# A two-layer encoder trunk on eight cores: what is loaded first, and which early weight chunks the odd cores skip

## The edit

The plain DMAs now carry four chunks only: 0 and 1 alone, 2 and 3 as one. Chunks 4 to 9 become pairs too. SyncE's queue loads x, identity, gain columns, chunk 0 and the row numbers (already integers, so that the conversion on GpSimd goes), then chunks 1, 2 and 3, the bias rows, and x_ext last. The broadcast biases (`load_preset`) wait until ScalarE has split 4 chunks, and `token_sum` until it has split 12. Slots 4 to 17 are to be cleared: ScalarE clears 4 and 5, VectorE 6 to 8, GpSimd 9 to 14, and 15 to 17 between its pair loads. The first pair waits for ScalarE's two clears and the row numbers, and no longer for chunk 6.

```diff
-FIRST = 10
-PAIRS_AFTER = 6
-PRESETS_AT = 8
-CLEAR_LATER = 14
+FIRST = 4
+PRESETS_AFTER = 4
+ACT_CLEARS = range(4, 6)
+DVE_CLEARS = range(6, 9)
+POOL_CLEARS = range(9, 15)
...
-            for n in range(FIRST):
-                if n == EXT_AT:
-                    sp.dma_start(x_ext[:], a["x_ext"]).then_inc(x_in[1], DONE)
-                if n == AHEAD:
-                    sp.dma_start(pair_at[:], a["pair_at"]).then_inc(pair_at_in, DONE)
-                    sp.dma_start(bias_rows[:], a["bias_rows"]).then_inc(bias_rows_in, DONE)
-                    sp.dma_start(token_sum[:], a["token_sum"]).then_inc(token_sum_in, DONE)
-                if n == PRESETS_AT:
-                    load_preset(PRESET)
-                sp.dma_start(raw[:, n, :], a["stream"][n]).then_inc(raw_in[n], DONE)
-            for g in range(PRESET + 1, V_GROUPS):
+            sp.dma_start(raw[:, 0, :], a["stream"][:, 0:D]).then_inc(raw_in[0], DONE)
+            sp.dma_start(pair_row[:], a["pair_at"]).then_inc(pair_row_in, DONE)
+            sp.dma_start(raw[:, 1, :], a["stream"][:, D:2 * D]).then_inc(raw_in[1], DONE)
+            sp.dma_start(raw[:, 2:4, :]..., a["stream"][:, 2 * D:4 * D]).then_inc(raw_in[2], DONE)
+            sp.dma_start(bias_rows[:], a["bias_rows"]).then_inc(bias_rows_in, DONE)
+            sp.dma_start(x_ext[:], a["x_ext"]).then_inc(x_in[1], DONE)
+            sp.wait_ge(hi_done, PRESETS_AFTER)
+            for g in range(PRESET, V_GROUPS):
                 load_preset(g)
...
             sp.wait_ge(hi_done, LOADS_AFTER)
+            sp.dma_start(token_sum[:], a["token_sum"]).then_inc(token_sum_in, DONE)
...
+                elif n in ACT_CLEARS:
+                    pool.wait_ge(act_cleared, len(ACT_CLEARS))
+                elif n in DVE_CLEARS:
+                    pool.wait_ge(dve_cleared, n + 2 - DVE_CLEARS[0] if n + 1 in DVE_CLEARS else len(DVE_CLEARS))
+                    if n + 1 in POOL_CLEARS:
+                        pool.wait_ge(pool_cleared, 1)
+                else:
+                    if n > POOL_CLEARS[0] and n + 1 not in POOL_CLEARS:
+                        for m in range(n, n + 2):
+                            if m not in POOL_CLEARS:
+                                clear(m)
+                    pool.wait_ge(pool_cleared, n + 2 - POOL_CLEARS[0])
...
-            pool.memset(tail[:], 0.0).then_inc(tail_set, 1)
-            for n in range(FIRST, CLEAR_LATER):
+            def clear(n):
                 pool.memset(raw[:, n, :], 0.0).then_inc(pool_cleared, 1)
-            pool.wait_ge(raw_in[0], DONE)
-            for n in range(CLEAR_LATER, RAW):
-                pool.memset(raw[:, n, :], 0.0).then_inc(pool_cleared, 1)
-            pool.wait_ge(pair_at_in, DONE)
-            nc.gpsimd.tensor_copy(pair_row[:], pair_at[:]).then_inc(pair_row_done, 1)
-            pool.wait_ge(pair_row_done, 1)
-            pool.wait_ge(pool_cleared, RAW - FIRST)
-            pool.wait_ge(raw_in[PAIRS_AFTER], DONE)
+            for n in POOL_CLEARS:
+                clear(n)
+            pool.wait_ge(pair_row_in, DONE)
             for k in range(PAIRS_EARLY):
                 pair(k)
+                if k == 2:
+                    pool.memset(tail[:], 0.0).then_inc(tail_set, 1)
...
+            for n in ACT_CLEARS:
+                nc.scalar.activation(raw[:, n, :], ones[:].broadcast_to([P, D]), ACT.Copy, scale=0.0).then_inc(act_cleared, 1)
             act.wait_ge(x_in[0], DONE)
...
+            for n in DVE_CLEARS:
+                nc.vector.memset(raw[:, n, :], 0.0).then_inc(dve_cleared, 1)
             dve.wait_ge(x_in[0], DONE)
```

More of the change, by code:

```diff
@@ L262, in build @@
         role = take("role", [P, 2])
-        pair_at = take("pair_at", [P, PAIRS_IN])
         pair_row = take("pair_row", [P, PAIRS_IN], U32)
@@ L344, in build @@
         idle, active = role[:, 0:1], role[:, 1:2]
-        raw_in = [sem(f"raw_in{s}") for s in range(RAW)]
+        raw_in = [sem(f"raw_in{s}") for s in range(FIRST)]
         uv_in = [sem(f"uv_in{s}") for s in range(UV)]
@@ L364, in build @@
         gain1_in = sem("gain1_in")
-        pair_at_in = sem("pair_at_in")
-        pair_row_done = sem("pair_row_done")
+        pair_row_in = sem("pair_row_in")
+        dve_cleared, act_cleared = sem("dve_cleared"), sem("act_cleared")
         pair_in = [sem(f"pair_in{s}") for s in range(RAW // 2)]
@@ L426, in chunk_in @@
             if n < FIRST:
-                eng.wait_ge(raw_in[n], DONE)
+                eng.wait_ge(raw_in[min(n, 2)], DONE)
             else:
@@ L441, in _ @@
             sp.dma_start(gain_cols[:], a["gain_cols"]).then_inc(gain_cols_in, DONE)
-            for n in range(FIRST):
-                if n == EXT_AT:
-                    sp.dma_start(x_ext[:], a["x_ext"]).then_inc(x_in[1], DONE)
-                if n == AHEAD:
-                    sp.dma_start(pair_at[:], a["pair_at"]).then_inc(pair_at_in, DONE)
-                    sp.dma_start(bias_rows[:], a["bias_rows"]).then_inc(bias_rows_in, DONE)
-                    sp.dma_start(token_sum[:], a["token_sum"]).then_inc(token_sum_in, DONE)
-                if n == PRESETS_AT:
-                    load_preset(PRESET)
-                sp.dma_start(raw[:, n, :], a["stream"][n]).then_inc(raw_in[n], DONE)
-            for g in range(PRESET + 1, V_GROUPS):
+            sp.dma_start(raw[:, 0, :], a["stream"][:, 0:D]).then_inc(raw_in[0], DONE)
+            sp.dma_start(pair_row[:], a["pair_at"]).then_inc(pair_row_in, DONE)
+            sp.dma_start(raw[:, 1, :], a["stream"][:, D:2 * D]).then_inc(raw_in[1], DONE)
+            sp.dma_start(raw[:, 2:4, :].rearrange("p a d -> p (a d)"), a["stream"][:, 2 * D:4 * D]).then_inc(raw_in[2], DONE)
+            sp.dma_start(bias_rows[:], a["bias_rows"]).then_inc(bias_rows_in, DONE)
+            sp.dma_start(x_ext[:], a["x_ext"]).then_inc(x_in[1], DONE)
+            sp.wait_ge(hi_done, PRESETS_AFTER)
+            for g in range(PRESET, V_GROUPS):
                 load_preset(g)
@@ L1963 @@
     everyone = {
-        "stream": stream[:FIRST],
+        "stream": stream[:FIRST].transpose(1, 0, 2).reshape(P, FIRST * D),
         "pairs": stream[FIRST:].reshape(PAIRS_IN, 2, P, D).transpose(0, 2, 1, 3).reshape(PAIRS_IN * P, 2 * D),
@@ L2027 @@
             "pair_at": (np.arange(PAIRS_IN)[None, :] * P + np.arange(P)[:, None]
-                        + twin * PAIRS_IN * P).astype(np.float32),
+                        + twin * PAIRS_IN * P).astype(np.uint32),
             "mask": mask,
@@ L2037 @@
     nc = bacc.Bacc("TRN2", target_bir_lowering=False, num_devices=1)
-    aps = {k: nc.dram_tensor(k, v.shape, F32, kind="ExternalInput").ap() for k, v in maps[0].items()}
+    aps = {k: nc.dram_tensor(k, v.shape, U32 if k == "pair_at" else F32, kind="ExternalInput").ap()
+           for k, v in maps[0].items()}
     out = nc.dram_tensor("y", (P, QUARTER), F32, kind="ExternalOutput").ap()
```

## The computation

```python
D_MODEL = 1024; SEQ = 256; DEPTH = 2        # one sequence
SG_BLOCK = 128; SG_GROUPS = 8; SG_HALF = 3 * D_MODEL
PEER_HEADS = 8; PEER_NKEYS = 128; PEER_TOPK = 16; PEER_DK = 256

def rmsnorm(x, g):
    return x * lax.rsqrt(jnp.mean(x * x, axis=-1, keepdims=True) + EPS) * g

def gmlp_mixer(h, w_in, b_in, ln_g, ln_b, w_s, b_s, w_out, b_out):
    z = jax.nn.gelu(h @ w_in + b_in, approximate=False)
    u, v = jnp.split(z, 2, axis=-1)
    v = layernorm(v, ln_g, ln_b).reshape(B, S // SG_BLOCK, SG_BLOCK, SG_GROUPS, SG_GROUP_DIM)
    w = jnp.where(mask[None], w_s, 0)                      # causal by chunks of 64
    sv = jnp.einsum('gij,bnjgc->bnigc', w, v) + b_s.T[:, :, None]
    return (u * sv.reshape(B, S, SG_HALF)) @ w_out + b_out

def peer_ffn(h, w_query, b_query, sub_keys, u_table, v_table):
    q = (h @ w_query + b_query).reshape(T, PEER_HEADS, 2, PEER_DK_HALF)
    scores = jnp.einsum('thpd,hpnd->thpn', q, sub_keys)
    ...                                                    # top 16 experts of a head, softmax gate
    act = jax.nn.gelu(jnp.einsum('td,tkd->tk', x, u_table[expert])) * gate
    return jnp.einsum('tk,tkd->td', act, v_table[expert])

def reference(x, ...):
    for layer in range(DEPTH):
        h = rmsnorm(x, norm_mix_g[layer])
        x = x + (gmlp_mixer if layer % 2 == 0 else swa_mixer)(h, ...)
        x = x + peer_ffn(rmsnorm(x, norm_ffn_g[layer]), ...)
    return rmsnorm(x, norm_out_g)
```

## Baseline

| what | value |
|---|---|
| median of 3 runs | 706.83 us |
| profiled execution, slowest core (core 0) | 705.5 us span |
| other even cores | 700.7 to 701.9 us |
| odd cores | 651.7 to 654.5 us |
| busy: PE, DVE, POOL, ACT | 83%, 75%, 46%, 29% |
| DMA of core 0 | 279.26 MB, mean 396 GB/s |

### Profiler output for the unedited kernel

The page is one execution under the profiler, slowest core; times in us unless marked ns, Lnnn a source line. Parts: engine busy times, 40 slices in busy tenths (PEclk is TensorE's granted clock), DMA queues, the critical chain, the costliest instruction groups (busy, mean ns, idle before and its releaser), DMA issues.

```text
span 705.5 us, 7173 instructions; the slowest of 8 cores (651.7 to 705.5 us)
## 1 busy us (share of the span) xinstructions
PE 584.6 (83%) x2112; PEld 284.5 (40%) x2112; DVE 530.3 (75%) x1261; ACT 206.0 (29%) x450; POOL 324.5 (46%) x273
## 2 busy tenths in 40 slices
PE   7999999995999999787786877978994776657777
PEld 4677777774555544232222322322652231101111
DVE  5487799978968798786968878765425869887665
ACT  5586788642121313020020202102331121202002
POOL 4333443225444465364654445854315346655440
PEclk9999999998899999999999999999997798777669
DMA  8999999999999999999999999999999999999996
GB/s 250 289 374 396 422 409 353 382 334 331 425 418 422 420 423 420 421 421 421 422 422 421 421 420 421 420 422 416 421 419 367 397 354 407 422 421 422 421 422 244
DMA packets 44325, 279.26 MB, mean 396 GB/s; under 512 B 6080, under 2 KB 6592, under 8 KB 12928
## 3 DMA queue, kind: packets, MB, share of 16 engines
q0 software_dynamic: 36944, 261.37, 90.8%
q1 hardware_dynamic: 7344, 17.45, 7.6%
HBM read 279.59 MB, written 0.26 MB: 397 GB/s over the span
## 4 chain that ended last, share of the span: by engine, by line
DMA 31%; PE 27%; DVE 25%; issue 9%; ACT 3%; SPq 2%; POOL 1%; another core or an unknown queue 1%; POOLq 0%; DVEq 0%; ACTq 0%
DMA uv<-experts,expert 21%; PE ps L1583 11%; DVE gain L1073 7%; DMA ws_rows<-ws_rows 4%; DMA uv<-experts,expert_uv 4%; DVE w_lo L852 4%; PE ps L1461 2%; PE ps L1504 2%; PE ps L1589 2%; DVE diag L1100 2%; DMA raw<-stream 2%; PE ps L1412 1%; PE ps L1868 1%; PE ps L1353 1%
## 5 line engine op out<-in xcount | busy, mean ns | idle before, releaser
L550 POOL DMA_INDIRECT uv<-experts,expert x187 | 232.4, 1243 | 230.5 <-PE ps L1583 127.2
L1583 PE MATMUL ps<-uv,diag 128*128 128x512 f32 x516 | 247.6, 614 | 50.6 <-DVE diag L1100 47.8
L1073 DVE CUSTOM_DVE_ANT_0 gain<-uv,h_sb 128x1024 f32<-128x1024 f32 x192 | 234.7, 1222 | 41.7 <-DMA uv<-experts,expert 41.0
L1583 PEld LDWEIGHTS ps<-uv,diag 128*128 128x128 f32 x516 | 91.5, 191 | 188.5 <-DVE diag L1100 114.6
L652 ACT ACTIVATE act_v<-dot 128x1 f32<-128x1 f32 x193 | 39.0, 202 | 350.0 <-DVE dot L1073 344.4
L1589 PE MATMUL ps<-uv,diag 128*64 128x512 f32 x256 | 91.8, 809 | 50.8 <-DVE diag L1100 48.7
L524 POOL DMA_INDIRECT raw<-pairs,pair_row x57 | 70.7, 1240 | 113.7 <-DVE w_lo L852 47.5
L852 DVE TENSOR_TENSOR w_lo<-raw,w_hi 128x1024 fp32r<-128x1024 f32 x72 | 84.8, 1219 | 21.2 <-ACT w_hi L600 21.0
L600 ACT ACTIVATE w_hi<-raw 128x1024 fp32r<-128x1024 f32 x72 | 75.1, 1057 | 28.7 <-PE ps L1355 15.2
L1100 DVE TENSOR_SCALAR diag<-ident,act_v,gate 128x128 f32<-128x128 f32 x128 | 45.4, 355 | 34.6 <-ACT act_v L652 33.5
L1589 PEld LDWEIGHTS ps<-uv,diag 128*64 128x64 f32 x256 | 15.2, 162 | 120.5 <-DVE diag L1100 112.8
(11 more groups left out here) (264 smaller groups left out, 585.2 us busy)
## 6 DMA issues: line engine op xcount, KB each, us to landing
raw<-stream SPq DMA_DIRECT2D x10, 512.0 KB, 10.8
gb<-ln_gb SPq DMA_DIRECT2D x8, 384.0 KB
uv<-experts,expert POOLq DMA_INDIRECT x187
keys<-keys SPq DMA_DIRECT2D x2, 1024.0 KB, 9.2
bias_bc<-bias_rows SPq DMA_DIRECT2D x4, 256.0 KB, 20.7
raw<-pairs,pair_row POOLq DMA_INDIRECT x57, 12.5
ws_rows<-ws_rows SPq DMA_DIRECT2D x1, 768.0 KB
x_sb<-x_win SPq DMA_DIRECT2D x1, 512.0 KB, 4.2
```

The source lines that it names most:

```text
L550: pool.indirect_dma_start(uv[:, n % UV, :], None, a[f"experts{layer}"], bass.IndirectOffsetOnAxis(expert[:, col:col + 1], 0), bounds_check ...
L1073: nc.vector.tensor_tensor_reduce(gain[:], uv[:, r, 0:D], rows_of, 1.0, 0.0, ALU.mult, ALU.add, dot[:, s:s + 1]).then_inc(dot_done, 1)
L1583: mm = nc.tensor.matmul(ps[:, ACC + half, :], diag[:, at_diag, :], uv[:, r, D + half * HALF:D + (half + 1) * HALF], start=s == 0, stop=last)
```

## Expected

The prediction took loads to bound the first 25 us, the only part the change acts in. Half of a ceiling of about 3.5 us (2.56 plus 0.5 to 1) was to survive, about -2 us: 704.8 us, range 701.5 to 709.0.

## Timing with the edit

Slower: a run takes 0.51% more time than it did.

The changed kernel takes 710.87 us (median of 18 runs) against 707.33 us for the kernel before in the same rounds: a ratio of 1.0051, 95% interval 1.0037 to 1.0066. It is about 3.5 us slower.

What follows compares the result with a forecast made beforehand.

Steps and rivals of the forecast that it cites:

- What bounds the kernel: First 25 us: loads bound the kernel, at 268 GB/s; from 24.8 us TensorE is busy 53.10 of 53.20 us.
- only the start of the dense work can move the end: Whole kernel: the end moves by what the start of the dense work moves, and no more.
- nothing later depends on a load: After 24.8 us earlier loads don't help by themselves; in the PEER layers TensorE waits for VectorE's diagonals, with no load changed.
- The ceiling: Start, before chunk 6: at most about 3.5 us to gain, from 2.56 us of TensorE idle and 0.5 to 1 us.
- The term for chunk 0: ScalarE's split of chunk 0, at 8.68 us before: less queued ahead of it, perhaps 0.5 to 1 us gained.
- the clears cost nothing: Start of the kernel: the three engines' clears lie under the wait for x and cost nothing.
- Chunk 3's split, at 15.10 us before, may slip by 1 to 3 us: ScalarE, early loads: pairs from about 9 us share the transfer engines, so this split may be 1 to 3 us later.
- the -2 us: Whole kernel: half of the roughly 3.5 us ceiling was expected to survive, about -2 us.
- The share of the engines: From about 9 us the pairs share the transfer engines with chunks 1 to 3, the bias rows and x_ext.
- The way to the other side: Chunk 3: x_ext near 20 us, split 5 us late, TensorE waits once, net loss 2 to 3 us, 709.5 us.
- that credit: At chunk 6, in the losing course: it is no longer late, leaving a net loss of 2 to 3 us.

## Afterwards

### Why the prediction was wrong

**The main cause.** The load of 64 extra tokens (x_ext, 256 KB) is last in SyncE's queue, and ScalarE takes it ahead of weight chunk 3. GpSimd's indirect loads of two chunks each (the pairs, 1 MB) are now issued from 8.0 to 10.4 us, and their bytes move from 13 to 14 us on. An even core whose SyncE queue isn't empty by then gets x_ext only after them. On three of the four even cores of the profiled execution 0.32 to 0.42 MB were left at 14 us; x_ext was taken at 19.9 to 21.1 us, ScalarE waited 3.5 to 5.2 us for it, and the expert gathers started 5.7 to 6.7 us later. On the fourth 2 packets were left, x_ext was taken at 14.5 us, and nothing was lost. Without that load, all else as changed, the kernel took 704.53 us against 706.46 before, where the change as it is took 710.87 against 707.33.

**What bounds the kernel: right for this change.** The forecast said that only the start of the dense work can move the end. On core 0 the first products of the extra tokens moved by 5.79 us (28.17 to 33.96) and the first expert gather by 5.68. That nothing later depends on a load was too strong, as the last point of this document shows.

**The gains: right in kind, and small.** The ceiling was put at 3.5 us: 2.56 us of idle TensorE and 0.5 to 1 us from an earlier chunk 0. The core on which x_ext was in time gained 2.07 us at the first gather (163.48 to 161.41), and the kernel without the x_ext load was 1.9 us faster than the one before, a part of it perhaps for the missing 256 KB. The term for chunk 0 did not come: three cores split it 0.9 to 1.9 us earlier, but chunk 1 then came 0.7 to 1.3 us later, and the core that gained split it 0.65 us later (9.32 for 8.67). New waits for pairs took their part: in the kernel without the x_ext load ScalarE waited 0.89 us at chunk 4 and 1.81 us at chunk 6 on its slowest core. That the clears cost nothing also held: they ended by 4.1 us on ScalarE and VectorE, which both then still waited 0.7 to 0.8 us for x, and after GpSimd's clears the first pair still waited 2.48 us for its row numbers.

**The step that failed: "Chunk 3's split, at 15.10 us before, may slip by 1 to 3 us", and the -2 us built on it.** It slipped by 5.9 us on core 0 (to 21.03). Two things were mis-sized.
- The share of the engines. The forecast let the pairs share them with everything from 9 us on. In fact they moved nothing before 13 to 14 us, and from then on almost everything: in 14 to 20 us on core 0 2.24 MB, for 0.32 MB of SyncE's queue. With the pairs held back until x_ext was in, x_ext was taken at 14.9 to 16.1 us on every even core, also on one that began as slowly as the three bad ones. With x_ext last but no early pairs it was taken at 14.4 to 15.8 us, and the time was 705.52 us against 705.02. With early pairs but x_ext ahead of chunks 2 and 3 it was 706.93 us against 705.02. The large loss needs both: the load late in the queue, and the pairs' bytes beside it.
- The clock, which the sum didn't hold at all. After 4.48 us without work TensorE ran chunk 3 and what follows in 4.79 us instead of 3.07, at a granted clock of 0.51. With five dummy products in that gap the clock stayed at 1.00 on one late core, the same stretch took 2.62 us, and 1.5 to 2.2 us came back up to the first gather. The Trainium skill, "TensorE: Matmul & The Clock Gate", section "What's actually happening", says that the throttled clock is the default and activity releases it; the trace agrees, with 0.51 granted on core 0 right after the wait and 1.00 in the 5.79 us of steady work that follow.

**The way to the other side was named and underpriced.** The forecast described this very course (x_ext near 20 us, chunk 3 split 5 us late) and gave it a net loss of 2 to 3 us and 709.5 us, since chunk 6 would no longer be late. On core 0 that credit was real, 1.86 us, but the clock's 1.72 us ate it, and the net was 5.8 us (5.93 + 1.72 - 1.86, where 5.93 is how much later TensorE began chunk 3). It was treated as the unlikely case, although the change itself had put x_ext behind the bias rows, which ScalarE needs after it.

**The slowest core.** The forecast spoke of one core. An event that hits some cores sets the time, since that is the maximum of four: over 17 runs 41 of 68 even-core spans were 705 us or more and 27 were not, and yet no run took less than 709.85 us.

### What to carry to other kernels

Before loads are moved to a second queue, list what is still outstanding on the first and in which order an engine takes it in: an in-order engine waits at that load's place in the program, however little of the work needs it. Large transfers started early can take most of the transfer engines from the other queue (here 88.8% of their time in 14 to 20 us), so the small load that is needed sooner goes ahead of them. That removes most of the loss and does not by itself make a gain: with x_ext ahead of chunks 2 and 3 the kernel took 706.93 us against 705.02. Holding the large ones back until it has landed is no cure either: a pair then took 8.8 to 9.6 us from issue to use, and the kernel with that wait took 712.62 us.

### What the runs showed of the hardware

- **Two ways to start, one on each of two neighbours.** In the changed kernel and the variants made from it an even core moved either 181 to 203 GB/s in its first 12 us, or 221 to 249 GB/s. In the first way chunk 0 is early (taken at 6.9 to 7.9 us) and chunk 1 late (11.2 to 12.2 us, 10.7 once), in the second chunk 0 is taken at 8.6 to 10.3 us. In all 24 pairs of an even core and the odd one after it, in six profiles, one core moved 176 to 206 GB/s and the other 221 to 251. In the kernel before, all eight moved 216 to 239 GB/s. The late x_ext belongs to the first way: on all eight even cores that started so with x_ext last and early pairs, it was taken at 18.8 to 21.3 us; on the four that started the second way at 14.5 to 15.7 us. Four odd cores that started the first way, whose pairs move nothing, took it at 15.4 to 17.4 us. Since no pair's bytes move in the first 12 us, the pairs' bytes don't make the two ways. Which of two neighbours starts the first way, and what in the change brings it about, was not tried and stays open.
- **An indirect pair is slow to begin.** Core 0 of the changed kernel issued its first pair at 8.69 us, and its first bytes moved after 14 us; with the pairs held back it was issued at 16.10 us, and the first bytes moved after 19 us. From issue to use by ScalarE the first pair took 6.9 to 8.5 us on the nine even cores on which ScalarE waited for it in the kernels with early pairs, and 8.8 to 9.6 us where it was held back.
- **A second place where a late load bites.** In the kernel with only x_ext and the bias rows moved, core 4's dense work was on time (first products of the extra tokens at 26.20 us), but VectorE waited 6.51 us for the load of `ws_rows` (768 KB) until 75.97 us, the first gather came at 167.30 us and the core ended at 705.7 us. From those products to the first gather it needed 141.1 us, for 135.3 us on most cores. In the kernel before, core 2 waited 2.78 us there without a loss; in the changed kernel and in those with x_ext ahead or not loaded no even core waited for it. Whether this is where the kernel before has its few long spans was not tried.
